# A fifth place for expert weights, token rows in block order, and a new order of work around the expert stage of one decoder layer

## The edit

Expert weights get a fifth place; since it lies on x after the attention, six of the eight x tiles are stored to HBM and read back near the end. The loops over experts are unrolled. Rows for the experts are written in block order (element k of each group of 8 goes to block k), by two ScalarE copies for each tile, so that their transposes read 128 neighbouring elements in place of every eighth. Around the shift column sums there are more products that nobody reads. Gate and up of expert 1 start ahead of the activation turn of expert 0, some waits of ScalarE and side work of VectorE move, and the two VectorE instructions that evacuate an expert's output become one. The last totals have four places in PSUM in place of three.

```diff
+    SLOTS = 5
+    LENT = 6
-        GU_AT, DN_AT = [64, 0, 16, 48], [80, 32, 40, 88]
+        GU_AT, DN_AT = [64, 0, 16, 48, 136], [80, 32, 40, 88, 152]
-        YS = [TP, YP[0].rearrange("p (b n) -> p b n", b=2), YP[1].rearrange("p (b n) -> p b n", b=2)]
-        SUM_AHEAD = 3
-        SUM_ON_DVE = (3, 4, 5, 6)
+        YS = [TP, YP[0].rearrange("p (b n) -> p b n", b=2), YP[1].rearrange("p (b n) -> p b n", b=2),
+              SQ.rearrange("p (b n) -> p b n", b=2)]
+        SUM_AHEAD = 4
+        SUM_ON_DVE = (4, 5, 6)
...
                 sp.wait_ge(xn_ready, t + 1)
                 sp.dma_start(xn_d[t * P:(t + 1) * P, :], XN[:, t % 2, :]).then_inc(xn_st[t % 2], 16)
+                if t < LENT:
+                    sp.dma_start(x1_d[t], X1[:, t, :]).then_inc(x1_st, 16)
             sp.wait_ge(wo_ready, 2 * NT)
             load_gate_up(2, 2, wexp_in[2])
             load_expert(3, 3, wexp_in[3], wdn_in[3])
-            with sp.Fori(1, NE // 4) as it:
-                for s in range(4):
-                    sp.wait_ge(gu_ready, 4 * it + (s - 3))
-                    load_gate_up(4 * it + s, s, wexp_in[s])
-                    sp.wait_ge(y_ready, 4 * it + (s - 3))
-                    load_down(4 * it + s, s, wdn_in[s])
+            sp.wait_ge(x1_st, 16 * LENT)
+            sp.wait_ge(pj_ready, number[("x1T", LENT - 1, 1)] + 1)
+            sp.wait_ge(xg_in[0], 16)
+            load_expert(4, 4, wexp_in[4], wdn_in[4])
+            for n in range(SLOTS, NE):
+                sp.wait_ge(gu_ready, n - SLOTS + 1)
+                load_gate_up(n, n % SLOTS, wexp_in[n % SLOTS])
+                sp.wait_ge(y_ready, n - SLOTS + 1)
+                load_down(n, n % SLOTS, wdn_in[n % SLOTS])
+
+            sp.wait_ge(gu_ready, NE - 2)
+            sp.wait_ge(y_ready, NE - 2)
+            for t in range(LENT):
+                sp.dma_start(X1[:, t, :], x1_d[t]).then_inc(x_in[t // 2], 16)
...
+            def row_blocks(t, half):
+                if half == 0 and t >= 2:
+                    act.wait_ge(xn_st[t % 2], 16 * (t // 2))
+                ns = slice(half * P // 2, (half + 1) * P // 2)
+                A(XN[:, t % 2, :].rearrange("p (k n) -> p k n", k=KD)[:, :, ns],
+                  X1[:, t, half * HALF:(half + 1) * HALF].rearrange("p (n k) -> p k n", k=KD), ACT.Copy).then_inc(ss2, 1)
...
             for t in range(NT - 1):
+                row_blocks(t, 0)
                 squares(t)
+                row_blocks(t, 1)
                 x1_evac(t)
...
-            act.wait_ge(gain_st, 96)
-            for i in range(2):
-                act.wait_ge(xn_st[i], 16 * NT // 2)
-            act.wait_ge(tab_ready, 1)
...
-                link(V.scalar_tensor_tensor(out=XN[:, t % 2, :], in0=X1[:, t, :], scalar=RR[:, t:t + 1], in1=GS2B[:],
+                link(V.scalar_tensor_tensor(out=XN[:, t % 2, :], in0=XN[:, t % 2, :], scalar=RR[:, t:t + 1], in1=GS2B[:],
...
-                V.tensor_tensor(YB[0:C, par, 0:HALF], YP[par][0:C, 0:HALF], GT2B[0:C, 0:HALF], ALU.mult)
-                V.tensor_tensor(YB[0:C, par, HALF:D], YP[par][0:C, HALF:D], GT2B[0:C, HALF:D], ALU.mult).then_inc(done, 1)
+                V.tensor_tensor(halves(YB[0:C, par, :]), halves(YP[par][0:C, :]), halves(GT2B[0:C, :]), ALU.mult).then_inc(done, 1)
...
-            unread(3, PJ[0])
+            unread(6, PJ[0])
             for part in range(2):
                 pe.wait_ge(ast_used, len(SCALE_SLICES) + KD + part)
                 column_sums(COL[3 + part], SUMS[1][:].rearrange("p (k n) -> p k n", k=KD), ONESF[:, 0:1],
                             range(part * KD // 2, (part + 1) * KD // 2))
+                if part == 0:
+                    unread(1, PJ[1])
             pe.wait_ge(mod1_ready, 1)
-            unread(2, XB[5])
+            unread(3, XB[5])
...
-                    last = TR(TP[:, k // 4, (k % 4) * C:(k % 4 + 1) * C], XG[0:C, slot, k::KD], IDENT[0:C, 0:C])
+                    last = TR(TP[:, k // 4, (k % 4) * C:(k % 4 + 1) * C], XG[0:C, slot, k * P:(k + 1) * P], IDENT[0:C, 0:C])
...
                 for k in range(KS, KD):
-                    MM(ps, XGTF[:, par, k - KS, :], WGU[s][:, :, k, :], start=(k == KS), stop=False)
+                    MM(ps, XGTF[:, par, k - KS, :], WGU[slot][:, :, k, :], start=(k == KS), stop=False)
+                if n == 1:
+                    turn_activation(0)
...
-            for _ in range(7):
-                MM(SQ[:, 0:HALF], IDENT[:], X1[:, 0, 0:HALF], start=True, stop=True)
+            for _ in range(5):
+                MM(SQ[:, 0:HALF], IDENT[:], X1[:, NT - 1, 0:HALF], start=True, stop=True)
```

More of the change, by code:

```diff
@@ L493, in layer_kernel @@
         table_zero = sem("table_zero")
-        zt_ready = sem("zt_ready")
         xtab_in = sem("xtab_in")
         xtab_ready = sem("xtab_ready")
-        wexp_in = [sem(f"wexp_in{s}") for s in range(4)]
-        wdn_in = [sem(f"wdn_in{s}") for s in range(4)]
+        wexp_in = [sem(f"wexp_in{s}") for s in range(SLOTS)]
+        wdn_in = [sem(f"wdn_in{s}") for s in range(SLOTS)]
+        x1_st = sem("x1_st")
         wdh_ready = sem("wdh_ready")
@@ L1139, in _ @@
                 square_half(t, 0)
+            act.wait_ge(gt1_in, 48)
+            chain(block_order(SH2B[:], XN[:, 0, :]))
+            chain(block_order(GS2B[:], XN[:, 1, :]))
             for t in range(NT - 1):
+                row_blocks(t, 0)
                 squares(t)
+                row_blocks(t, 1)
                 x1_evac(t)
+            row_blocks(7, 0)
             square_half(7, 1)
@@ L1145, in _ @@
             row_root(7)
+            row_blocks(7, 1)
             for g in range(2):
@@ L1149, in _, with rows_high @@
             act.dma_start(xn_d[(NT - 1) * P:NT * P, :], XN[:, (NT - 1) % 2, :]).then_inc(xn_st[(NT - 1) % 2], 16)
-            act.wait_ge(gain_st, 96)
-            for i in range(2):
-                act.wait_ge(xn_st[i], 16 * NT // 2)
-            act.wait_ge(tab_ready, 1)
[L1155 to L1161, removed]
+            def rows_high(n):
+                par = n % 2
+                act.wait_ge(t_ready, n + 1)
+                if n >= 2:
+                    act.wait_ge(gu_ready, n - 1)
+                A(XGTH[:, par, 0:4], TP[:, 0, 0:4 * C].rearrange("p (k n) -> p k n", k=4), ACT.Copy)
+                A(XGTF[:, par], TP[:, 1, (KS - 4) * C:4 * C].rearrange("p (k n) -> p k n", k=KD - KS), ACT.Copy)
+                A(XGTH[:, par, 4:KS], TP[:, 1, 0:(KS - 4) * C].rearrange("p (k n) -> p k n", k=KS - 4),
@@ L1162, in rows_high, with weights_high @@
                   ACT.Copy).then_inc(xgth_ready, 1)
-            def weights_high(it, s, part, first):
+            def weights_high(n, part):
                 if part == 0:
[L1166 to L1193, removed]
+                    act.wait_ge(wexp_in[n % SLOTS], 32 * (n // SLOTS + 1))
@@ new lines, in weights_high, with activation_high @@
+                    if n >= 2:
+                        act.wait_ge(gu_ready, n - 1)
+                elif n >= 1:
+                    act.wait_ge(wg_used, 2 * n - 2 + part)
+                A(WGH[(NCH * n + part) % 4][:], WGU[n % SLOTS][:, :, KC * part:KC * part + KC, :],
+                  ACT.Copy).then_inc(wgh_ready, 1)
+            def activation_high(n):
+                act.wait_ge(att_turned, n + 1)
+                A(ATTH[:], GU[n % 2][:, 0:FB * C].rearrange("p (j c) -> p j c", j=FB), ACT.Copy).then_inc(atth_ready, 1)
@@ new lines, in down_high, with expert_step @@
+            def down_high(n):
+                act.wait_ge(wdn_in[n % SLOTS], 16 * (n // SLOTS + 1))
+                if n >= 2:
+                    act.wait_ge(y_ready, n - 1)
+                A(WDH[n % 2][:], WDN[n % SLOTS][:], ACT.Copy).then_inc(wdh_ready, 1)
+            def expert_step(n):
+                if n + 1 < NE:
+                    rows_high(n + 1)
+                if n >= 1:
+                    activation_high(n - 1)
+                if n + 1 < NE:
+                    weights_high(n + 1, 0)
+                down_high(n)
+                if n + 1 < NE:
@@ L1194, in expert_step @@
                     for part in range(1, NCH):
-                        weights_high(*after, part, False)
-                act.wait_ge(gu_ready, 4 * it + s + 1)
-                A(SIL[:], GU[s % 2][0:C, 0:FF], ACT.Silu).then_inc(sil_ready, 1)
+                        weights_high(n + 1, part)
+                act.wait_ge(gu_ready, n + 1)
+                A(SIL[:], GU[n % 2][0:C, 0:FF], ACT.Silu).then_inc(sil_ready, 1)
             for part in range(NCH):
-                weights_high(0, 0, part, True)
+                if part == NCH - 1:
+                    act.wait_ge(gain_st, 96)
+                    for i in range(2):
+                        act.wait_ge(xn_st[i], 16 * NT // 2)
+                    act.wait_ge(tab_ready, 1)
@@ L1201, in _ @@
+                weights_high(0, part)
             A(TOCK[:], RR[:, 0:1], ACT.Silu)
[L1202 to L1205, removed]
+            rows_high(0)
+            for n in range(NE):
```

(157 more changed lines are left out.)

89 lines of the change are left out of this document (49 added, 40 removed).

## What the kernel has to compute

```python
for l in range(DEPTH):                       # DEPTH = 1; x is (1, 1024, 1024) float32
    mod = c_act @ w_ada[l] + b_ada[l]
    sh1, sc1, gt1, sh2, sc2, gt2 = jnp.split(mod, 6, axis=-1)
    h = modulate(rmsnorm(x, norm1_g[l]), sh1, sc1, dt)
    mix = hybrid_mixer(h, ...)               # six units of gated linear attention, then @ w_out
    x = x + gt1[:, None, :] * mix
    h2 = modulate(rmsnorm(x, norm2_g[l]), sh2, sc2, dt)
    ffn = hierarchical_moe(h2, ...)          # top 1 of 4 groups, top 2 of its 8 experts, SwiGLU 1024 -> 256 -> 1024
    x = x + gt2[:, None, :] * ffn
return modulate(rmsnorm(x, norm_f_g), sh_f, sc_f, dt)
```

## Where the time went without the edit

| what | value |
|---|---|
| time, median of 3 | 1040.6 us (1040.38 to 1042.59) |
| profiled execution, its own time | 1039.79 us |
| its span | 1038.0 us |
| TensorE busy | 981.2 us, 95% |
| VectorE, ScalarE, GpSimd busy | 797.5, 530.4, 109.1 us |
| mean DMA rate over the span | 206 GB/s |
| chain that ended last | TensorE 66%, VectorE 15%, DMA 10%, ScalarE 4% |

### Profiler output for the unedited kernel

One profiled execution on the slowest core, in us unless ns is written; L12 is line 12 of the kernel. 1 busy time (PEld: TensorE's weight loads), 2 busy tenths in 40 slices (PEclk: granted clock), 3 DMA queues, 4 the chain that ended last, 5 costly groups with the idle time before them and its releaser, 6 DMA issues.

```text
span 1038.0 us, 15568 instructions
## 1 busy us (share of the span) xinstructions
PE 981.2 (95%) x5698; PEld 771.5 (74%) x5698; DVE 797.5 (77%) x1486; ACT 530.4 (51%) x930; POOL 109.1 (11%) x151
## 2 busy tenths in 40 slices
PE   5899998999899999999999999899999999999996
PEld 5669688978897998989988888466666666666642
DVE  7859879836983886958676768898888888787828
ACT  4555532654275555555663323465665656565522
POOL 0201101000100000010010000121221221212100
PEclk9899999999999999999999999999999999999998
DMA  9823633232324233230185434589999999999375
GB/s 364 250 80 105 199 105 103 62 101 61 105 61 122 82 93 111 62 102 1 58 333 164 183 141 182 186 292 363 372 370 367 372 366 358 368 355 349 105 306 205
DMA packets 81033, 206.78 MB, mean 199 GB/s; under 512 B 11878, under 2 KB 40630, under 8 KB 72780
## 3 DMA queue, kind: packets, MB, share of 16 engines
q1 hardware_dynamic: 59232, 156.25, 41.8%
q0 software_dynamic: 15120, 43.72, 13.2%
q10 hardware_dynamic: 6620, 6.00, 1.8%
HBM read 189.61 MB, written 24.71 MB: 206 GB/s over the span
## 4 chain that ended last, share of the span: by engine, by line
PE 66%; DVE 15%; DMA 10%; ACT 4%; issue 3%; SPq 1%; ACTq 0%; DVEq 0%; POOLq 0%
PE PS L1999 13%; PE PS L2001 12%; PE PS L2000 12%; DMA WGU<-in_w_exp_up 7%; PE PS L2297 4%; PE PS L2083 3%; PE PS L2305 3%; PE PS L2303 3%; PE PS L2304 3%; DVE AT L1466 3%; PE PS L2288 2%; PE PS L2408 1%; DVE ACC L1264 1%; DMA AST<-in_w_ada 1%; PE PS L2133 1%
## 5 line engine op out<-in xcount | busy, mean ns | idle before, releaser
L1999 PE MATMUL PS<-WH,HT 128*128 128x256 f32 x512 | 146.8, 287 | 1.3 <-ACT GVH L924 1.3
L2000 PE MATMUL PS<-WL,HT 128*128 128x256 f32 x512 | 144.8, 283 | 0.0
L2001 PE MATMUL PS<-WH,HL 128*128 128x256 f32 x512 | 144.8, 283 | 0.0
L1825 DVE TENSOR_TENSOR WGL<-WGU,WGH 128x1024 fp32r<-128x1024 f32 x96 | 116.9, 1219 | 18.1 <-ACT WGH L1171 16.8
L1466 DVE COPY_PREDICATED AT<-MASK,PS 128x64 f32<-128x64 uint8 x320 | 72.8, 228 | 63.1 <-PE PS L2094 44.0
L1171 ACT ACTIVATE WGH<-WGU 128x1024 fp32r<-128x1024 f32 x96 | 98.5, 1064 | 33.6 <-DMA WGU<-in_w_exp_up 28.1
L1999 PEld LDWEIGHTS PS<-WH,HT 128*128 128x128 f32 x512 | 98.2, 192 | 4.0 <-issue 4.0
L2000 PEld LDWEIGHTS PS<-WL,HT 128*128 128x128 f32 x512 | 98.2, 192 | 0.0
L2001 PEld LDWEIGHTS PS<-WH,HL 128*128 128x128 f32 x512 | 98.1, 192 | 0.0
L2303 PE MATMUL PS<-WGH,XGTH 128*96 128x512 f32 x192 | 88.3, 460 | 0.0
L1863 DVE TENSOR_TENSOR WDL<-WDN,WDH 128x2048 fp32r<-128x2048 f32 x32 | 73.4, 2293 | 17.6 <-ACT WDH L1181 17.5
(11 more groups left out here) (355 smaller groups left out, 2259.0 us busy)
## 6 DMA issues: line engine op xcount, KB each, us to landing
WGU<-in_w_exp_gate SPq DMA_DIRECT2D x32, 1024.0 KB, 12.6
WGU<-in_w_exp_up SPq DMA_DIRECT2D x32, 1024.0 KB, 18.5
WDN<-in_w_exp_down SPq DMA_DIRECT2D x32, 1024.0 KB, 13.5
AR<-in_w_ada POOLq DMA_DIRECT2D x32, 512.0 KB, 4.2
WF<-in_w_in SPq DMA_DIRECT2D x28, 512.0 KB, 5.6
AST<-in_w_ada SPq DMA_DIRECT2D x16, 512.0 KB, 8.6
AR<-in_w_ada_final POOLq DMA_DIRECT2D x16, 512.0 KB, 4.7
YG<-expert_rows SPq DMA_DIRECT2D x8, 1024.0 KB, 12.3
```

Source lines behind the costliest of these rows:

```text
L1825: V.tensor_tensor(WGL[s][:, :, ks, :], WGU[s][:, :, ks, :], WGH[(NCH * s + c) % 4][:].bitcast(F32), ALU.subtract).then_inc(wgl_ready, 1)
L1999: MM(ps, wh, xh, start=first, stop=False)
L2000: MM(ps, wh, xl, start=False, stop=False)
L2001: return MM(ps, wl, xh, start=False, stop=last)
```

## On the chip

New time over old: 0.9957, so close to no change.

| | before | after |
|---|---|---|
| time, median of 9 | 1040.38 us (1037.71 to 1042.59) | 1035.96 us (1033.19 to 1037.68) |
| profiled execution, its own time | 1039.79 us | 1035.25 us |
| its span | 1038.0 us | 1033.4 us |

The ratio is 0.9957, with a 95% interval of 0.9944 to 0.9969: faster by 0.43%, about 4.4 us, half of the 9 us that were forecast and inside the stated range.

A forecast was written before the change was run, and what follows sets the result against it. TensorE was taken to bound most of the expert stage, with waits for weights from 851 us on. Gains 2 + 5 + 1.9 + 0.7 less 0.6 made 9.0 us, giving 1031.6 us, range 1027.5 to 1037.

The forecast's parts named there:

- the waits for weights go: Late experts, from 851 us: a fifth place starts the weight stream about 10 us earlier and ends TensorE's waits, 5 us.
- leads of TensorE: Front and beginning of the experts: products fill TensorE's gaps, gaining 2 us and 1.9 us.
- The terms behind the last expert: End of the kernel: a fourth place takes one DVE addition out of the chain, 0.7 us.
- 2 us from the shift column sums: Front: more unread products keep TensorE at 2.4 GHz through the sixteen column sums, 2 us.
- 1.9 us from the beginning of the experts: Before the first activation turn: the next expert's first products fill TensorE's idle time, 1.9 us.
- all terms up to there: Front through expert weights: column sums 2, weight waits 5, first experts 1.9, less 0.6 us for copies and x rows.
- The fourth place in PSUM: End: takes one DVE addition (1.22 us) out of the chain; products pace the next total, so 0.7 us.
- The transposes of block-ordered rows: Experts: reading rows in blocks may shorten the transposes, but then DMA binds; nothing counted.
- The strongest way to the other side: ScalarE's two copies a tile delay evacuations 1.4 us for each of eight tiles, 11 us, giving 1043 us; slower: 0.06.
- The 0.6 us that the prediction took off: Cost of ScalarE copying row tiles into block order and x rows travelling out and back in quiet stretches, 0.6 us.

The follow-up runs named there:

- three edits at once: Changed kernel, side work out of the last expert, ScalarE's waits ahead of the first weight copy, expert 4's load held for expert 2's rows: 1034.66 us, ratio 0.9941.

## Afterwards

### Why the prediction was half right

The direction was right, and the main cause of the gain was named: on the last experts TensorE waits for weights, and a fifth place lets their stream begin sooner (with four places the changed kernel took some 5.7 us more by the ratios). The sum, 9 us, was twice the 4.4 us measured. The step that cost most was one that was missing, the side work moved into the last expert: 3.9 us in the traces. A second failed in its mechanism, that the waits for weights go and that leads of TensorE add to this: as much was waited as before, and by the last weights the sum was 1 us too high. The terms behind the last expert gave 0.5 us more than forecast: 9.0 - 3.9 - 1.0 + 0.5 = 4.6 us, the difference of the two traces.

**What the time hangs on.** The last weights arrive some 290 us after the stream has begun, and later where DMA stood idle in between. In the kernel before, the load of expert 4 is issued at 674.70 us and the last weights are in use at 965.51 us: 290.8 us for 28 experts, 10.4 us each. With four places in the changed kernel it was 677.48 to 968.70 us, 291.2 us; with five places and the load held until the rows of expert 2 had landed, 667.35 to 957.92 us, 290.6 us. Where TensorE had no wait for weights, an expert took 9.48 us in the changed kernel.

In all ten traces DMA moved 365 to 369 GB/s from 700 to 900 us, at a share of 1.00 to 1.01; the whole way took 289.1 to 299.2 us, and with five places it was the longer the emptier DMA was from the beginning of the stream to 700 us: 289.1 and 290.6 us at a share of 0.99 and 0.98, 293.6 us at 0.93 in the changed kernel, 299.2 us at 0.80. The beginning moved by 10.0 us, to 664.66 us, some 8 us of it by the fifth place and 1.97 us since the stage began earlier, and the last weights moved by 7.3 us; with four places and all other edits the kernel took 1043.6 us, ratio 1.0012 (0.9998 to 1.0027), where the changed kernel had 0.9957. That is the main cause of the measured gain.

**Step that failed: the waits go, and leads of TensorE add to that.** The prediction let 5 us of weight waits go and added 2 us from the shift column sums and 1.9 us from the beginning of the experts. The waits did not go. From expert 2 to expert 30, 28 steps, the kernel before took 276.9 us, 5.3 us more than at 9.70 us each; the changed kernel took 271.1 us, 5.4 us more than at its 9.49 us each. With four places and all other edits it was 279.6 us, 13.9 us more: the fifth place took some 8.5 us of waiting off, more than the 5 us forecast, and TensorE's leads and faster steps came back as waiting.

The local effects of the two leads were there: at the front 2.46 us (the third group of four transposes at 43.47 us before, 41.01 us after), and 2.3 us in the step from expert 0 to 1 (9.06 us before, 6.76 us after). But of the front's lead 1.97 us were left at the router, and 1.50 us at expert 1, since the first rows came 0.65 us later than before. With expert 2 beginning 4.15 us earlier, by three edits at once, the same 28 steps took 275.0 us, 9.3 us more than at 9.49 us each: nearly all of the lead became waiting, and the last weights were only 0.3 us earlier (the load of expert 4 was issued 2.69 us later there). The front's lead alone is not settled: with the unread products as before the changed kernel took 1034.5 us, no more than with them, though in its trace the last weights came 1.77 us later.

Counted by what the last weights show, all terms up to there gave 7.3 us, where the sum had 2 + 5 + 1.9 - 0.6 = 8.3 us. That these lie so near is luck, as a term too low met terms too high, and the difference of 1 us is no larger than that between executions, as the way of the stream took 290.8 and 293.1 us in two kernels that are the same up to the last expert. A part of the stream's 10.0 us was lost as well, since it now took 293.6 us: the load of expert 4, released by the first rows, leaves gaps when the first places come free late (DMA share 0.43 at 684 to 686 us).

**Step that was missing: side work in the last expert.** The change puts VectorE's look-up of the tokens' picked slots into the last expert, next to the pair weights and extra experts that stood there. All of it, 5.5 us of VectorE, stands ahead of the last activation product. The prediction did not price it. From the last weights to the end of the last down the kernel before took 20.99 us and the changed one 24.86 us: 1.5 us since the product came late, and 2.4 us since TensorE, idle for 1.76 and 1.01 us around it, fell to 1.2 GHz, so that the last down took 5.43 us in place of 3.05 us. In four other traces with this work in the last expert that way is 23.7 to 24.0 us, as the clock was back at 2.4 GHz before the last down ended; in the three traces of five-place kernels without it, it is 20.9 us. With the picked slots done a second time in the last expert of the kernel before, and nothing else, that kernel's ratio was 1.0028 (1.0015 to 1.0041), 2.9 us more, with the last down at half clock in its trace. By the traces this is 2.7 to 3.9 us of the 4.6 us that the sum was too high; the time bears it out on the kernel before, not on the changed one.

**What stays open.** Taken out of the last expert of the changed kernel, the side work gave back its 4.0 us in the trace (20.89 us from the last weights on), but not in the time: 1036.07 us, ratio 0.9950 (0.9934 to 0.9965), as in that trace the last weights arrived 4.45 us later than in the changed kernel's. Nor did the time show it on the kernel whose load of expert 4 was held back (0.9940 with the side work, 0.9941 without). With ScalarE's waits also put back ahead of the first weight copy, the kernel without the side work was at 0.9910 (0.9891 to 0.9929), some 9.4 us under the kernel before; with those waits alone it was at 0.9933 (0.9915 to 0.9951). Whether the late weights are the edit's doing or how its executions happened to fall isn't settled: runs of one kernel lie up to 7 us apart.

**Terms that held, and those of no account.** The fourth place in PSUM was put at 0.7 us; from the end of the last down on, 1.2 us were gained in all, 1.0 us of them from TensorE's first product on the returned expert rows on (998.20 to 1038.0 us before, 994.59 to 1033.4 us after). The transposes of block-ordered rows fell from 0.86 to 0.66 us an expert; that was left out of the sum because DMA binds, and the traces agree: the lead over the kernel before grew from 1.50 us at expert 1 to 5.3 us at expert 20, and TensorE's steps from expert to expert grew longer from expert 23 on, where before they did from expert 20 on. The strongest way to the other side, ScalarE's copies holding up the evacuations, did not come about: the router products in the middle of that work began 1.97 us ahead of the kernel before (639.46 against 641.43 us). The 0.6 us that the prediction took off for these copies and for x's way out and back came from no row; the lead shrank by 0.5 us from the front to the router, from whatever cause, and two executions with the same front differ by 1.3 us there.

### What to carry to other kernels

Ask of each stage which resource ends it, and when that resource could begin: here the last weights came 289 to 299 us after the beginning of the weight stream, sooner where DMA had no gaps, and what moved that beginning, filled a gap, or stood behind the last load counted. Before adding a lead of another engine ahead of such a stage, ask which of these it does. Work that is out of the way in the middle of a loop is on the path in the last iteration, and an idle time of a few us there costs again through the clock.

### What the hardware showed that was not expected

**GpSimd's issue of a gather waits for VectorE.** The issue takes 0.96 us in most cases. When it came in the changed kernel while VectorE ran weight splits back to back, with both inputs in SBUF, it took 3.43 us and ended 0.94 us after the last of them (661.19 against 660.25 us), as though it had only begun then. The Trainium skill, page "SBUF — State Buffer", section "Who interferes with whom", says that a VectorE instruction with two SBUF inputs contends with a GpSimd instruction that reads SBUF, and that the order of issue decides which of them is blocked; the trace agrees. The Trainium skill says in the same section that `tensor_tensor` did not stall a DMA that GpSimd prepares; here `tensor_tensor` with two SBUF inputs went with an issue of 3.43 us, and the measurement decides. How long the issue stands is not settled: with ScalarE's waits put back it took 1.75 us beside the same three splits and ended ahead of the last of them (659.91 against 661.27 us).

**A bulk load holds up small gathers.** Issued just ahead of a gather, 3 MB of weights made its rows come into use after about 11 us (665.12 to 676.10 us, in the kernel with the side work taken out of the last expert); with no such load beside it, the first gather of the kernel before needed 4.3 us from issue to use (659.73 to 664.05 us).

**Reading every eighth element costs TensorE's weight loads.** The load of a 96x128 block took 207 ns in the median with every eighth element and 141 ns with neighbours, and eight transposes 0.86 against 0.66 us. The Trainium skill, page "SBUF — State Buffer", section "Door 1: The DMA port swizzle", says that SBUF has lines of 16 bytes and that accesses which cross to a new line pay for it. The measured numbers agree in direction.
